# The prompt's input projection moved around the samples' output projection, with single weight loads and the second block's index sums on GpSimd

## What was changed

The prompt's in0 now stands on PE between the samples' wa and out, and the prompt's in1 between out and q0. The prompt's weights are loaded one unit at a time, each as soon as its own slot is free, with a semaphore for each slot. The samples' last queries and key scores (4 transposes of 4 tiles and 4 scores) are spread over units gf+1 to gf+5 of the prompt walk. VectorE's order beside the prompt walk changes (`chosen(0)`, `indexed(0)`, `top_keys(1, 1)` and `chosen(1)` come later), and the index products and sums of sample block 1 go from VectorE to GpSimd, as those of block 0 were.

```diff
+LAST_QUERIES = {U_GF + 1: (4, 5), U_GF + 2: (6, 7)}
+LAST_SCORES = {U_GF + 4: (0,), U_GF + 5: (1,)}
+AFTER_SAMPLES = {u: U_OUT - SLOTS + u for u in range(SLOTS)}
+AFTER_SAMPLES.update({KC + u: U_Q - SLOTS + u for u in range(SLOTS)})
+AFTER_SAMPLES.update({U_GF + u: UNITS - SLOTS + u for u in range(SLOTS)})
+AFTER_PROMPT = {U_OUT + u: KC - SLOTS + u for u in range(SLOTS)}
+AFTER_PROMPT.update({U_Q + u: 2 * KC - SLOTS + u for u in range(SLOTS)})
...
-                def prompt_pairs(u0, u1, source):
+                def prompt_units(u0, u1, w, n0):
+                    v = w[bass.ds(l, 1)].rearrange("o (k p) n -> p (o k) n", p=P)
+                    for i, u in enumerate(range(u0, u1)):
+                        if u in AFTER_SAMPLES:
+                            wait_lo(sp, l, AFTER_SAMPLES[u])
+                        else:
+                            sp.wait_ge(raw_used, l * UNITS + u + 1 - SLOTS)
+                        sp.dma_start(raw[:, u % SLOTS, :], v[:, i, n0:n0 + UW]).then_inc(raw_landed[u % SLOTS], 16)
-                    for i, u in enumerate(range(u0, u1, 2)):
-                        if u >= SLOTS:
-                            sp.wait_ge(raw_used, l * UNITS + u - 2)
-                        else:
-                            wait_lo(sp, l, UNITS - SLOTS + u + 1)
-                        sp.dma_start(raw[:, u % SLOTS:u % SLOTS + 2, :], source(i)).then_inc(raw_landed[u // 2 % 2], 16)
                 def pairs(u0, u1, source):
                     for i, u in enumerate(range(u0, u1, 2)):
-                        if u >= SLOTS:
+                        if u in AFTER_PROMPT:
+                            sp.wait_ge(raw_used, l * UNITS + AFTER_PROMPT[u] + 2)
+                        elif u >= SLOTS:
                             wait_lo(sp, l, u - 3)
...
+                prompt_units(U_IN, U_IN + KC, a["w_in"], 0)
                 sp.wait_ge(rows_stored, l * 32 + 32)
                 sp.wait_ge(att_done, l + 1)
                 sp.dma_start(GATE1, gate_rows[bass.ds(l, 1), 0, 1, :].to_broadcast([P, D])).then_inc(gate1_landed, 16)
                 pairs(U_OUT, U_Q, weights(a["w_out"], 0))
+                prompt_units(U_IN + KC, U_GF, a["w_in"], UW)
...
-                prompt_pairs(U_IN, U_IN + 8, weights(a["w_in"], 0))
-                prompt_pairs(U_IN + 8, U_GF, weights(a["w_in"], UW))
-                prompt_pairs(U_GF, U_WF, weights(a["w_gate"], 0))
+                prompt_units(U_GF, U_WF, a["w_gate"], 0)
...
@@ GpSimd, layer
-                for t in range(NB - 1):
+                for t in range(NB):
+                    if t:
+                        root_prompt(2 * l + 1)
                     s = t % 2
-                    pool.wait_ge(place_ready, l * (NB - 1) + t + 1)
+                    pool.wait_ge(place_ready, l * NB + t + 1)
...
-                root_prompt(2 * l + 1)
@@ TensorE, layer
                     if u0 == U_WA:
+                        pe.wait_ge(xn_ready_p, l * 2 + 1)
+                        turn_prompt("hp", XNP)
                         pe.wait_ge(att_done, l + 1)
...
+                prompt_pass("in0", HTP, 0, halves(htp_ready, l * 4))
                 turned_pass("ms", M, lambda k: pe.wait_ge(m_ready, l * 2 + k // 4 + 1) if k % 4 == 0 else None,
                             U_OUT, ACC_USE["s", l, "out"], KC)
+                prompt_pass("in1", HTP, 0, lambda k: None)
                 turned_pass("h2s", XN, xn(2), U_Q, ACC_USE["s", l, "q0"], 2 * KC)
...
-                pe.wait_ge(pq_ready, l * 2 + 2)
-                for j in range(4, 8):
-                    query(j)
-                pe.wait_ge(pqt_ready, l * 2 + 2)
-                for t in range(NB):
-                    for n in range(2):
-                        score(1, t, n)
-                pe.wait_ge(xn_ready_p, l * 2 + 1)
-                turn_prompt("hp", XNP)
-                prompt_pass("in0", HTP, 0, halves(htp_ready, l * 4))
-                prompt_pass("in1", HTP, 0, lambda k: None)
@@ VectorE, indexed(t)
-                    if t < NB - 1:
-                        dve.drain().then_inc(place_ready, 1)
-                    else:
-                        dve.drain()
-                        for q in range(2):
-                            index = SIF[:, s, :, q, :].rearrange("p h (o a) -> p h o a", o=1).to_broadcast([P, HEADS, TOPK, TOPK])
-                            dve.tensor_tensor(OH[q], OH[q], index, ALU.mult)
-                        dve.drain()
-                        for q in range(2):
-                            dve.tensor_reduce(SEL[:, t, q], OH[q], AX, ALU.add)
-                        dve.drain()
+                    dve.drain().then_inc(place_ready, 1)
@@ VectorE, order
                 top_keys(0, 1)
-                chosen(0)
-                indexed(0)
                 scores_softmax(0)
                 gate_prompt(0, "gf")
                 scores_softmax(1)
                 probabilities_prompt(0)
                 probabilities_prompt(1)
                 merge_prompt(0, "wf")
-                top_keys(1, 1)
+                chosen(0)
                 gate_prompt(1, "gp")
                 merge_prompt(1, "wp")
+                indexed(0)
+                top_keys(1, 1)
+                gate_prompt(2, "ga")
                 chosen(1)
-                gate_prompt(2, "ga")
                 merge_prompt(2, "wa")
                 indexed(1)
```

More of the change, by code:

```diff
@@ L76 @@
             U_GF + 7: ("s", 0), U_GP: ("s", 1), U_GP + 2: ("y", 0), U_GP + 4: ("t", 0), U_GP + 6: ("t", 1), U_GA: ("v", 0)}
+LAST_QUERIES = {U_GF + 1: (4, 5), U_GF + 2: (6, 7)}
+LAST_SCORES = {U_GF + 4: (0,), U_GF + 5: (1,)}
+assert all(u in BESIDE_P for u in (*LAST_QUERIES, *LAST_SCORES))
 STEPS = HEADS * NB
@@ L126, in _bank_tables @@
     for l in range(DEPTH):
-        for s, blocks in (("s", NB), ("p", 1)):
-            for name, _, _ in PASSES:
-                passed((s, l, name), blocks, "a" if name in BY_ACT_PASSES else "v", name == "out")
+        for s, names in (("s", ("in0", "in1", "gf", "wf", "gp", "wp", "ga", "wa")), ("p", ("in0",)), ("s", ("out",)), ("p", ("in1",)),
+                         ("s", ("q0", "q1")), ("p", ("gf", "wf", "gp", "wp", "ga", "wa", "out", "q0", "q1"))):
+            for name in names:
+                passed((s, l, name), NB if s == "s" else 1, "a" if name in BY_ACT_PASSES else "v", name == "out")
         if l + 1 < DEPTH:
@@ L149, in _bank_tables @@
         small("v", *[("bs", l) + x for i in BESIDE for x in i])
+        small("a", *[("hp", l, g) for g in range(2)])
         small("v", *[("ms", l, k) for k in range(KC)])
@@ L153, in _bank_tables @@
         small("a", *[("ss", l, 0, t, q) for t in range(NB) for q in range(2)])
-        small("a", *[("qs", l, j) for j in range(4, 8)])
-        small("a", *[("ss", l, 1, t, q) for t in range(NB) for q in range(2)])
-        small("a", *[("hp", l, g) for g in range(2)])
         for u in sorted(BESIDE_P):
+            small("a", *[("qs", l, j) for j in LAST_QUERIES.get(u, ())])
+            small("a", *[("ss", l, 1, t, q) for t in LAST_SCORES.get(u, ()) for q in range(2)])
             small("v" if BESIDE_P[u][0] == "s" else "a", ("bp", l) + BESIDE_P[u])
@@ L358, in build @@
         rows_stored = sem("rows_stored")
-        raw_landed = [sem("raw_landed0"), sem("raw_landed1")]
+        raw_landed = [sem(f"raw_landed{i}") for i in range(SLOTS)]
         raw_used = sem("raw_used")
@@ L557, in layer @@
                 pairs(U_OUT, U_Q, weights(a["w_out"], 0))
+                prompt_units(U_IN + KC, U_GF, a["w_in"], UW)
+                for t, src in ((dft_p, "dft_p"), (pool_p, "pool_p")):
+                    sp.dma_start(t, a[src]).then_inc(pconst_landed, 16)
+                for g in range(2):
+                    sp.dma_start(GTBP[:, g, :], a["b_gate"][bass.ds(l, 1), 2 * g, :].to_broadcast([P, D])).then_inc(bgate_landed_p, 16)
+                sp.dma_start(GATE1P, gate_rows[bass.ds(l, 1), 0, 0, :].to_broadcast([P, D])).then_inc(gate1p_landed, 16)
                 pairs(U_Q, U_Q + 4, weights(a["peer_wq"], 0))
@@ L575, in layer @@
                                  ZP[:, n0:n0 + 512].rearrange("p (h d) -> p h d", h=HEADS)).then_inc(kv_stored, 16)
-                prompt_pairs(U_WF, U_GP, weights(a["w_fourier"], 0))
-                prompt_pairs(U_GP, U_WP, weights(a["w_gate"], 2 * UW))
+                prompt_units(U_WF, U_GP, a["w_fourier"], 0)
+                prompt_units(U_GP, U_WP, a["w_gate"], 2 * UW)
                 sp.wait_ge(gtbp_free, l + 1)
                 sp.dma_start(GTBP[:, 0, :], a["b_gate"][bass.ds(l, 1), 1, :].to_broadcast([P, D])).then_inc(bgate_landed_p, 16)
-                prompt_pairs(U_WP, U_GA, weights(a["w_pool"], 0))
-                prompt_pairs(U_GA, U_WA, weights(a["w_gate"], UW))
-                prompt_pairs(U_WA, U_OUT, weights(a["w_attn"], 0))
+                prompt_units(U_WP, U_GA, a["w_pool"], 0)
+                prompt_units(U_GA, U_WA, a["w_gate"], UW)
+                prompt_units(U_WA, U_OUT, a["w_attn"], 0)
```

(93 more changed lines are left out.)

## The program it belongs to

```python
h = rmsnorm(x, g_attn) * (1 + scale1) + shift1
zf, zq, zk, zv, zp = jnp.split(h @ w_in, IN_SPLITS, axis=-1)          # 1024 -> 2048 columns
branch_f = fourier_mix(zf) @ w_fourier
branch_a = attn @ w_attn                                              # attention of zq, zk, zv
branch_p = pool_mix(zp, w_pool_grp, pool_scale) @ w_pool
gf, ga, gp = jnp.split(jax.nn.sigmoid(h @ w_gate + b_gate), 3, axis=-1)
x = x + gate1 * ((gf * branch_f + ga * branch_a + gp * branch_p) @ w_out)
h2 = rmsnorm(x, g_ffn) * (1 + scale2) + shift2
q = (h2 @ peer_wq).reshape(B, L, 8, 2, 128)
s = jnp.einsum('blhpc,hpnc->blhpn', q, peer_keys)
sv, si = lax.top_k(s, 16)
cand = (sv[..., 0, :, None] + sv[..., 1, None, :]).reshape(B, L, 8, 256)
cid = (si[..., 0, :, None] * 128 + si[..., 1, None, :]).reshape(B, L, 8, 256)
top, pos = lax.top_k(cand, 16)
eid = jnp.take_along_axis(cid, pos, axis=-1)
g = jax.nn.softmax(top, axis=-1)
x = x + gate2 * sum_k g[k] * gelu(peer_u[eid[k]] . h2) * peer_v[eid[k]]
```

## The kernel as it stood

| quantity | value |
|---|---|
| measured, median of 3 | 3088.42 us (3085.93 to 3094.46) |
| profiled execution | 3086.08 us, span 3083.8 us |
| busy share: PE, VectorE, ScalarE, GpSimd | 85%, 73%, 41%, 42% |
| mean granted TensorE clock | 0.931 |
| layer 1, 1800 to 1840 us (samples wa, out): PE busy, clock | 33.91 us of 40, 0.91 |
| layer 1, 1840 to 1880 us (samples out, q0) | 29.35 us of 40, 0.83 |
| layer 1, 1880 to 1920 us (samples q0, q1) | 39.74 us of 40, 1.00 |
| layer 1, 1920 to 1960 us (last scores, prompt in0) | 31.03 us of 40, 0.95 |
| layer 1, 1960 to 2120 us (prompt walk) | 136.56 us of 160, 0.86 to 1.00 |
| VectorE's index products and sums of sample block 1 (L1903, L1906), layer 1 | 4.5 + 4.5 us |
| GpSimd's, of sample block 0, layer 1 | 1965.94 to 1984.55 us |

### One profiled run, no edit

The page is one execution under the profiler, slowest core; times in us unless marked ns, Lnnn a source line. Parts: engine busy times, 40 slices in busy tenths (PEclk is TensorE's granted clock), DMA queues, the critical chain, the costliest instruction groups (busy, mean ns, idle before and its releaser), DMA issues.

```text
span 3083.8 us, 42725 instructions
## 1 busy us (share of the span) xinstructions
PE 2616.6 (85%) x14564; PEld 2042.2 (66%) x14564; DVE 2236.8 (73%) x4292; ACT 1271.1 (41%) x2320; POOL 1282.3 (42%) x966
## 2 busy tenths in 40 slices
PE   5799788856799999999978988884579999999996
PEld 1476654315688888888867666432568888888885
DVE  0335564448699999999993544565868999999998
ACT  0333332106455555455543333211544555555553
POOL 0554621007544444444437455200754444444441
PEclk6799899958999999999989999997899999999998
DMA  9743447595799999999965334663579999999995
GB/s 329 250 150 100 145 168 244 196 336 153 264 366 376 353 375 356 362 376 367 367 248 184 107 135 145 207 227 109 157 260 353 375 362 376 368 373 379 367 377 188
DMA packets 262282, 842.73 MB, mean 273 GB/s; under 512 B 33488, under 2 KB 104848, under 8 KB 224528
## 3 DMA queue, kind: packets, MB, share of 16 engines
q1 hardware_dynamic: 177328, 567.09, 52.0%
q0 software_dynamic: 73728, 268.47, 21.6%
q10 hardware_dynamic: 11104, 5.82, 0.7%
HBM read 805.09 MB, written 39.95 MB: 274 GB/s over the span
## 4 chain that ended last, share of the span: by engine, by line
issue 36%; DVE 27%; DMA 16%; POOL 9%; DVEq 6%; ACT 2%; PE 2%; ACTq 1%; POOLq 1%; SPq 0%; PEldq 0%; PEld 0%
DMA raw<-in_experts 11%; POOL wlo L667 8%; DVE wlo L1992 8%; DVE u L1742 6%; DVEq L2025 5%; DVE u L2003 4%; DVE u L1981 4%; DMA raw<-in_w_ada 3%; DVE u L2013 3%; ACT whi L996 1%; ACTq L1084 1%; DVEq L1987 1%; PE acc L1151 1%; DVE u L1984 1%; DMA raw<-in_peer_wq 0%
## 5 line engine op out<-in xcount | busy, mean ns | idle before, releaser
L673 POOL DMA_INDIRECT u<-in_u_rows,rowid x256 | 474.1, 1852 | 904.4 <-DVE u L1742 716.9
L1992 DVE TENSOR_TENSOR wlo<-raw,whi 128x1024 fp32r<-128x1024 f32 x512 | 624.6, 1221 | 116.8 <-ACT whi L996 80.6
L1502 PE MATMUL aux<-lt_hi,whi 128*128 128x256 f32 x2048 | 606.5, 296 | 71.2 <-DVE wlo L1992 69.4
L996 ACT ACTIVATE whi<-raw 128x1024 fp32r<-128x1024 f32 x512 | 536.5, 1049 | 153.4 <-DMA raw<-in_experts 152.7
L1502 PE MATMUL aux<-lt_hi,wlo 128*128 128x256 f32 x2048 | 584.8, 286 | 0.0
L1502 PE MATMUL aux<-lt_lo,whi 128*128 128x256 f32 x2048 | 584.7, 285 | 0.0
L1502 PEld LDWEIGHTS aux<-lt_hi,whi 128*128 128x128 f32 x2048 | 396.4, 194 | 144.5 <-DVE wlo L1992 128.7
L667 POOL TENSOR_TENSOR wlo<-raw,whi 128x1024 fp32r<-128x1024 f32 x144 | 355.5, 2479 | 267.1 <-ACT whi L822 266.9
L1514 PE MATMUL acc<-whi,bt_hi 128*128 128x512 f32 x1024 | 405.8, 396 | 13.4 <-DVE bt_lo L2022 13.2
L1514 PE MATMUL acc<-wlo,bt_hi 128*128 128x512 f32 x1024 | 404.5, 395 | 0.0
L1514 PE MATMUL acc<-whi,bt_lo 128*128 128x512 f32 x1024 | 401.4, 392 | 0.0
(11 more groups left out here) (211 smaller groups left out, 3841.5 us busy)
## 6 DMA issues: line engine op xcount, KB each, us to landing
raw<-in_experts SPq DMA_DIRECT2D x256, 1024.0 KB
raw<-in_w_ada SPq DMA_DIRECT2D x96, 512.0 KB, 5.4
raw<-in_w_gate SPq DMA_DIRECT2D x48, 1024.0 KB, 5.1
raw<-in_w_in SPq DMA_DIRECT2D x32, 1024.0 KB, 5.3
raw<-in_peer_wq SPq DMA_DIRECT2D x32, 1024.0 KB, 5.1
gmat<-u SPq DMA_DIRECT2D x32, 1024.0 KB, 5.1
z<-gmat SPq DMA_DIRECT2D x32, 1024.0 KB, 8.5
raw<-in_w_out SPq DMA_DIRECT2D x16, 1024.0 KB, 5.0
```

Source lines behind the costliest of these rows:

```text
L673: pool.indirect_dma_start(UROWS[:, j % UBUF, :], None, a["u_rows"], bass.IndirectOffsetOnAxis(ap=ROWID[:, j:j + 1], axis=0))\
L996: act.activation(whi[:, i % SLOTS], raw[:, i % SLOTS], ACT.Copy).then_inc(expert_hi, 1)
L1502: mm = pe.matmul(b[:, 0:TS], w[:, slot, c * P:(c + 1) * P], x[:, c, :], start=(c == 0 and i == 0), stop=(c == KC - 1 and i == 2))
L1992: dve.tensor_tensor(wlo[:, i % SLOTS], raw[:, i % SLOTS], whi[:, i % SLOTS].bitcast(F32), ALU.subtract)\
```

## Timing with the edit

About level: a run takes 0.37% less time than it did.

The changed kernel takes 3079.12 us (median of 20 runs, 3066.87 to 3093.54) against 3090.82 us for the kernel before (median of 20 beside it, 3078.45 to 3102.11). The ratio is 0.9963 with a 95% interval of 0.9947 to 0.9978: faster by 11.7 us, where 38 us had been forecast, and just inside the predicted range. The profiled execution took 3091.53 us, more than its kernel's median, so stretches are compared here and not spans.

A forecast was written before the change was run, and what follows sets the result against it. PE's order of work, one queue of samples' and prompt's walks, was taken to bound the kernel. Per layer 31 us removed, less 8 for the ring and 4 for VectorE, left 19, 38 for two: 3050 us, between 3022 and 3080.

The forecast's parts named there:

- single loads of the prompt's weights: Prompt walk: single loads and an earlier first start remove about 11 of 15 us of waits for weights a layer.
- idle at the two handovers around "out", removed and given back: PE between samples and prompt: handovers of 9.7 and 3.2 us plus smaller waits, 13 us removed; 8 us a layer given back.
- clock, earlier start and the bare last scores: Clock falls at both handovers, 5 us together; samples' last scores no longer stand bare before the prompt, 2 us.
- VectorE's choice ahead of the last merge: Prompt walk: VectorE makes the second block's choice before the last merge, about 4 us of wait for PE.
- index sums on GpSimd: Sums moved to GpSimd free 9 us of VectorE, off PE's path; GpSimd has time for them.
- the ring: Weight slots passing from prompt to samples: first pair lands after 5.3 us, wlo 2.5 more; 4 us lost in each of two handovers.
- The forecast rival: Ring handovers cost 12 us in two places, VectorE's held-up merges 12 more: 3105 us; chance 0.08 for slower by over 0.3%.

## Review

### Why the prediction was wrong

The prediction had the sign right and the size wrong: 11.7 us were gained of 38 forecast. That the time still lies within the forecast range of 3022 to 3080 us, 0.9 us from its end, is luck: the steps behind it were off. The main cause is that the prompt's input projection, which looked like PE work that could be put into idle places, had covered the samples' selection on VectorE (their top-key searches, choices and index work). With it moved, PE waits 14.3 us at the prompt's last merge where it waited 2.1, in layer 1. When the second block's choice was put behind the prompt's RMSNorm, off that path, the wait was 3.3 us and the kernel took 3058.08 us in place of 3079.12. In the kernel before with single loads alone, where the projection still stands in its old place, the wait stayed at 2.1 us and the kernel took 3062.07 us.

Layer 1 in terms of the walk, the stretch from the samples' last wa matmul to the prompt's last matmul (287.4 us before, 282.2 after), all from the traces of the kernels before and after, and of the kernel before with single loads alone:

| term | forecast, us | measured, us |
|---|---|---|
| single loads of the prompt's weights | 11 | 13.7 |
| idle at the two handovers around "out", removed and given back | 13 - 8 = 5 | 0 |
| clock, earlier start and the bare last scores | 7 | 9.6 |
| VectorE's choice ahead of the last merge | -4 | -12.2 |
| index sums on GpSimd | 0 | -4.2 |
| not accounted for | | -1.7 |
| sum | 19 | 5.2 |

- Single loads. The prediction gave them 11 us a layer. This was right and a little low (it left out the waits for w_out, w_attn and w_pool, 4.1 us): the kernel before with only this change has walks shorter by 13.7 and 15.7 us and takes 3062.07 us against 3093.89 beside it. A 512 KB load lands after 3.8 us and a pair of 1,024 KB after 5.7, and a single load starts as soon as one slot is free, with three units still before PE. The Trainium skill, "DMA: Bandwidth & Descriptors", section "Measured (HBM→SBUF, 128 partitions, SWDGE, issued from GpSimd)", advises to batch DMAs to at least 1 MiB for 75% of peak. Here halving them brought more than the whole gain, and the measurement decides. In the prompt's walk from gf on the loads moved 227 GB/s before and 245 with single loads, where slices of the expert phase have over 370, so the DMA engines were not at their limit there.

- The handovers. The prediction said that moved units would fill 13 us of idle time around "out" and that the ring would take 8 back. PE's idle pieces at the two places sum to 16.2 us before (0.8, 3.2, 1.7; 9.7, 0.2, 0.7), all of them waits for VectorE, and to 16.2 us after (0.3, 0.3, 3.2, 2.2; 0.3, 0.4, 0.2, 7.0, 2.3). In sum nothing was filled. Two of the pieces after, 3.2 and 7.0 us, are waits for the first split weights behind the prompt's units: 10.2 us where 8 were forecast. The longer one began with a late load. The first pair of peer_wq was issued at 1891.20 us and landed 9.6 us later, not 5.3 as the prediction took; two prompt units and five small transfers issued just before it landed from 1891.24 to 1898.21 us (in layer 0 it took 10.0 us). That these held it up was not tested. Then ScalarE began at 1900.78 us, GpSimd's first split at 1901.91, which takes 2.4, and PE's matmul at 1904.36, as these rows of three timelines (ScalarE, GpSimd, PE) show:

```profile
1900.78 2.00 ACT L842 ACTIVATE whi<-raw 128x1024 fp32r<-128x1024 f32 x2 [14.99 <-DMA raw<-in_peer_wq]
...
1901.91 9.35 POOL L686 TENSOR_TENSOR wlo<-raw,whi 128x1024 fp32r<-128x1024 f32 x4 [15.13 <-ACT whi L842]
...
1904.36 0.77 PE L1196 MATMUL acc<-whi,lt_hi 128*128 128x512 f32 x1 [6.97 <-issue]
```

  The 2.2 and 2.3 us, one in each of the samples' passes out and q0, are VectorE again. It splits PE's turned tile there, and ahead of each wait its CAST took 2.2 us and its TENSOR_TENSOR 2.6, with GpSimd at the weights' splits beside them. Most such pairs took 0.28 and 0.42 us in the kernel before. Rows of VectorE, GpSimd and PE:

```profile
1862.76 2.22 DVE L1690 CAST lt_hi<-u 128x256 fp32r<-128x256 f32 x1
1864.90 2.57 DVE L1692 TENSOR_TENSOR lt_lo<-u,lt_hi 128x256 fp32r<-128x256 f32 x1
...
1860.07 9.65 POOL L686 TENSOR_TENSOR wlo<-raw,whi 128x1024 fp32r<-128x1024 f32 x4 [1.50 <-ACT whi L842]
...
1867.55 0.50 PE L1196 MATMUL acc<-whi,lt_hi 128*128 128x512 f32 x1 [2.20 <-DVEq L1693]
```

  The first part of the walk is still 15.6 us shorter than with single loads alone (130.0 for 145.6). Six of these are postponed work. Of the other 9.6, 5.9 are the waits at the start of the prompt's in0 and in1 (1.0, 0.3, 4.7 and 0.3 us with single loads alone, 0.4 now), and about 1 is the prompt's transposes that went ahead of wa; the remainder was not taken apart. The term that it answers to was forecast as 5 us of clock and 2 of bare scores. The dips of the clock are still there: 0.91 and 0.83 granted in the 40 us windows from 1800 and 1840 us before, 0.91 and 0.87 in those from 1840 and 1880 us after. So the 9.6 us came near the forecast by another way.

- VectorE's selection. This is the step that failed. The prediction named it, "VectorE now does the second block's choice ahead of the last merge, about 4 us of wait for PE", and the wait grew by 12.2 us. It did not ask what VectorE had been doing while PE ran in0 and in1, and how late the last scores would reach it: 14 us after gf's start in place of some 45 us ahead of it. From these scores to the last merge VectorE was busy for 66.57 of 75.5 us. With VectorE's old order put back the kernel took 3089.86 us; the wait at the merge was 2.1 us again, but 9.8 and 1.4 us of waits stood at the prompt's softmax and probabilities.

- The index sums. The prediction said that they free 9 us of VectorE off PE's path and that GpSimd has time for them, and put them at nothing. They were off PE's path, but in GpSimd's hands they cost 4.2 us a layer, because GpSimd began them just as VectorE normalised the prompt, which is on PE's path: 4.97 us for an instruction of 0.75. With the sums back on VectorE the wait behind it was 5.2 us in place of 9.4, and the walks 4.2 us shorter in each layer; the kernel took 3074.31 us, which its runs don't separate from 3079.12. The Trainium skill, "SBUF — State Buffer", section "Who interferes with whom", says that VectorE and GpSimd share one pair of ports, that an instruction of either holds it to its end, and that tensor_scalar can enter a mode that needs it. The trace agrees: the instruction lasted about as long as the GpSimd product of 4.7 us that it met.

- The other side. The forecast rival, slower at 3105 us through the ring and VectorE together, gave each 12 us: the ring's handovers cost 10.2 us and the selection 12.2 in layer 1. What kept the kernel faster was that the single loads brought all that they were counted for.

- What is left open. The changed kernel with the second block's choice put behind the prompt's RMSNorm (3058.08 us, ratio 0.9846 to 0.9925) and the kernel before with single loads alone (3062.07 us, 0.9886 to 0.9938) are not separated by their runs. No run shows that moving the projection pays, even with the choice out of its way.

### What to carry to other kernels

Before moving PE work into an idle place, list what the other engines do under it where it stands now: work that only covers something is not free to move. In an in-order chain judge an engine by its load between the last input and the first output that someone waits for, not by its share of the span. When a change has several parts, price each alone; here one part was worth about 30 us and all together 11.7. Work handed to a less busy engine can slow the busy one while both run: look at what runs beside it.

### What the runs showed of the hardware that was not expected

- A VectorE instruction that starts beside a GpSimd tensor instruction can take several times its length: TENSOR_SCALAR of 128x1024 in the changed kernel 4.97 us for 0.75, and in the same trace a 128x128 TENSOR_TENSOR (L1754) 3.76 us for 0.29 with the sums on VectorE, and a 128x256 CAST (L1906) 2.20 for 0.29. In the samples' walk, beside GpSimd's weight splits, a CAST of 128x256 took 2.22 for 0.28 and the TENSOR_TENSOR behind it 2.57 for 0.42. It is not each one: two TENSOR_TENSORs of 128x512 (L1648, with one input in `acc`) took 1.28 us in all at 2031.76 us, while GpSimd was at work. Eight MAX8 took 1.65 us with GpSimd at work, as without it. Before the change GpSimd's sums ran from 1965.98 us on, when VectorE was idle.
- Two loads of 512 KB, each into a slot of its own, fed PE better than one of 1,024 KB: with nothing else changed 6.2 us of waits for the prompt's weights in layer 1, after 19.
- Loads of one size did not land in one time: the 1,024 KB pair of peer_wq issued right behind two prompt units and five small transfers took 9.6 us, a pair of w_out in the same trace 5.9 (1841.93 to 1847.79 us). Whether the transfers ahead of it were the cause was not tested.
